# First adaLN mixer of a decoder trunk: the opening norm with tokens on partitions, shift and scale by halves of the features, the first two projections begun on four of eight feature tiles

**Trace summary.** One profiled execution on the slowest core, in us unless ns is written; L12 is line 12 of the kernel. 1 busy time (PEld: TensorE's weight loads), 2 busy tenths in 40 slices (PEclk: granted clock), 3 DMA queues, 4 the chain that ended last, 5 costly groups with the idle time before them and its releaser, 6 DMA issues.

```text
span 1324.2 us, 18961 instructions
## 1 busy us (share of the span) xinstructions
PE 1242.6 (94%) x8045; PEld 709.8 (54%) x8045; DVE 372.5 (28%) x914; ACT 222.0 (17%) x499; POOL 116.2 (9%) x147
## 2 busy tenths in 40 slices
PE   6999999999999999999888999999999999999887
PEld 3444467555555555545445457755555555555444
DVE  3474873411011010111015983331101101011012
ACT  1313442401111110101110024231100101010001
POOL 2002000220030030030000010010000000000000
PEclk9999999999999999999999998999999999999999
DMA  9985687899999999999999772889999999999994
GB/s 363 408 333 148 274 362 286 356 420 428 428 427 426 428 428 429 426 428 428 426 425 406 297 294 101 341 344 411 427 427 427 427 427 428 429 427 427 427 427 202
DMA packets 54809, 502.13 MB, mean 379 GB/s; under 512 B 5104, under 2 KB 6392, under 8 KB 23616
## 3 DMA queue, kind: packets, MB, share of 16 engines
q1 hardware_dynamic: 50832, 493.05, 89.6%
q0 software_dynamic: 2304, 5.11, 1.3%
q10 hardware_dynamic: 1584, 2.69, 0.5%
HBM read 493.47 MB, written 7.36 MB: 378 GB/s over the span
## 4 chain that ended last, share of the span: by engine, by line
PE 70%; DMA 19%; DVE 7%; ACT 2%; issue 1%; SPq 0%; ACTq 0%; DVEq 0%; PEldq 0%
PE B L900 26%; PE B L918 13%; DMA ring<-in_moe_w 11%; PE A L928 7%; DMA both<-in_moe_w 5%; PE A L820 4%; PE B L724 4%; PE B L737 2%; PE B L667 2%; DMA ring<-in_ada_w 2%; PE B L631 2%; DVE work L1571 1%; PE B L620 1%; PE B L1062 1%; DVE work L1262 1%
## 5 line engine op out<-in xcount | busy, mean ns | idle before, releaser
L900 PE MATMUL B<-ring,work 128*64 128x256 f32 x2592 | 308.0, 391 | 10.0 <-DMA ring<-in_moe_w 10.0
L900 PEld LDWEIGHTS B<-ring,work 128*64 128x64 f32 x2592 | 180.4, 135 | 127.0 <-issue 16.6
L918 PE MATMUL B<-ring,work 128*64 128x512 f32 x880 | 199.1, 594 | 5.5 <-DMA ring<-in_moe_w 4.7
L1565 DVE TENSOR_TENSOR work<-work,B 128x256 f32<-128x256 f32 x64 | 39.5, 617 | 570.2 <-PE B L900 564.8
L928 PE MATMUL A<-work 128*128 128x256 f32 x512 | 118.1, 384 | 15.9 <-DVE work L1571 15.9
L918 PEld LDWEIGHTS B<-ring,work 128*64 128x64 f32 x880 | 61.2, 136 | 110.6 <-issue 96.1
L928 PEld LDWEIGHTS A<-work 128*128 128x128 f32 x512 | 94.6, 190 | 35.4 <-issue 23.8
L1990 ACT COPY work<-B 64x512 f32<-64x512 f32 x64 | 37.2, 582 | 449.8 <-PE B L918 449.8
L1571 DVE COPY work<-B 64x512 f32<-64x512 f32 x64 | 43.8, 684 | 196.2 <-PE B L918 196.2
L2267 POOL COPY work<-work 128x512 f32 x60 | 37.0, 617 | 691.8 <-PE B L900 645.3
L1982 ACT ACTIVATE work<-B 128x256 f32<-128x256 f32 x64 | 24.6, 384 | 321.4 <-PE B L900 321.4
(11 more groups left out here) (307 smaller groups left out, 1081.5 us busy)
## 6 DMA issues: line engine op xcount, KB each, us to landing
ring<-in_moe_w SPq DMA_DIRECT2D x136, 2048.0 KB, 25.2
work<-in_moe_w SPq DMA_DIRECT2D x25, 2048.0 KB, 25.9
ring<-in_ada_w SPq DMA_DIRECT2D x24, 2048.0 KB, 19.8
both<-in_moe_w SPq DMA_DIRECT2D x19, 2048.0 KB, 30.4
early<-in_moe_w SPq DMA_DIRECT2D x10, 2048.0 KB, 24.5
ring<-in_ev_w_in SPq DMA_DIRECT2D x6, 2048.0 KB, 16.7
ring<-in_od_w_in SPq DMA_DIRECT2D x4, 2048.0 KB, 17.1
ring<-in_ev_w_out SPq DMA_DIRECT2D x2, 2048.0 KB, 16.9
```

What stands on the lines that cost most here:

```text
L900: ins = pe.matmul((B5, B6)[m][64 * h:64 * h + 64, FH * m:FH * m + FH], xs[:, k, :], w[:, k, :].rearrange("p (q h j) -> p h q j", h=2, j=2) ...
L918: ins = pe.matmul(B7[64 * m:64 * m + 64, :], hidTb[:, k % 2, k // 2, :], w[:, k, 512 * m:512 * m + 512], start=(k == 0), stop=(k == KF - 1))
L1565: dve.tensor_tensor(hid[:, :].rearrange("p (j q) -> p q j", j=2), silu_a[:, 0:FH].rearrange("p (q j) -> p q j", j=2), B6[:, FH:FF].rearran ...
```

**Timings so far.**

- median of 3 runs: 1324.87 us (1324.52 to 1326.47)
- profiled execution, span: 1324.2 us
- TensorE (PE) busy: 1242.6 us, 94%
- VectorE (DVE) busy: 372.5 us, 28%
- ScalarE (ACT) busy: 222.0 us, 17%
- HBM read over the span: 493.47 MB, 378 GB/s
- chain that ended last: PE 70%, DMA 19%, DVE 7%, ACT 2%, issue 1%

**Computes.**

```python
c_act = jax.nn.silu(c)
mod = c_act @ ada_w[l] + ada_b[l]                      # ada_w[l]: 1024 x 6144
sh1, sc1, g1, sh2, sc2, g2 = jnp.split(mod, 6, axis=-1)
h = rms_norm(x) * (1.0 + sc1[:, None, :]) + sh1[:, None, :]
z = h @ w_in                                           # even mixer, 1024 x 3368
aq, ak, av, bq, bk, bv, iq, ik, iw = _split(z, EVEN_SPLIT)
# iq, ik, iw: the indexer; its scores pick the 64 keys of each query
logits = jnp.einsum('bqhd,bsd->bqhs', qi_blk, k_idx, preferred_element_type=F32)
```

**Change tried.** The norm of the first mixer is computed with tokens on partitions: ScalarE squares and sums each row of `x`, VectorE scales the rows, and TensorE transposes the scaled rows (`n0` to `n3`) into `hT` ahead of the transposes of `x` itself; the squares and the sums by matmul are gone. The first four slots of `ada_w` hold, instead of 256 rows of 2048 columns, 512 rows of 1024 columns: shift and scale of features 0 to 511 (half a, slots 0 and 1), and of features 512 to 1023 (half b, slots 2 and 3). The loads are reordered: half a, projection 0, the upper rows of projection 1, half b, the lower rows of projection 1, projection 2, and the next `ada_w` slots after that. TensorE runs projections 0 and 1 (chunks 6 and 0) on feature tiles 0 to 3 as soon as half a is modulated, with the matmuls of half b between them, and then on tiles 4 to 7; projection 1 accumulates in banks of `A4`, which the index logits use after it. The second `ada_w` pass (`ada_rows(0, 1)`) moves from between the two blocks of index logits to behind projection 2. ScalarE's and VectorE's work between the evacuations of projections 0 and 1 stays as it was. The diff, cut to its core (semaphores that were merged, and counts that follow from the new order, are left out):

```diff
-LOADS0 = ([("ada", 0, j) for j in range(4)] + [("in", 0), ("in", 1)] + [("ada", 0, j) for j in range(4, 8)]
-          + [("in", q) for q in range(2, 7)] + [("ada", 0, j) for j in range(8, 12)]
+LOADS0 = ([("ada", 0, 0), ("ada", 0, 1), ("in", 0), ("in", 1), ("ada", 0, 2), ("ada", 0, 3), ("in", 2)]
+          + [("ada", 0, j) for j in range(4, 8)] + [("in", q) for q in range(3, 7)] + [("ada", 0, j) for j in range(8, 12)]
           + [("ada", 1, j) for j in range(4)] + [("out", 0), ("out", 1)])
...
+USED_FIRST = [0, 1, 4, 5, 2, 3]
...
+    if n < 6:
+        return USED_FIRST.index(n)
...
                 w_in, w_out = (a["ev_w_in"], a["ev_w_out"]) if l == 0 else (a["od_w_in"], a["od_w_out"])
                 for q, what in enumerate(LOADS0 if l == 0 else LOADS1):
                     n = q + (0, N_MIX1)[l]
-                    if what[0] == "ada":
+                    if (l, what) == (0, ("in", 2)):
+                        n1, ch = n_of(0, "in", 1), IN0_ORDER[1]
+                        sp.dma_start(slot8(n1)[:, 4:8, :], w_in[0, 512:1024, 512 * ch:512 * ch + 512].rearrange("(k p) n -> p k n", p=P)).then_inc(slot_full[slot(n1)], 16)
+                    if what[0] == "ada" and l == 0 and what[1:] < (0, 4):
+                        half, kh = divmod(what[2], 2)
+                        slot_free(n)
+                        for s_ in range(2):
+                            sp.dma_start(slot4(n)[:, :, 512 * s_:512 * s_ + 512],
+                                         a["ada_w"][0, 512 * kh:512 * kh + 512, 1024 * s_ + 512 * half:1024 * s_ + 512 * half + 512]
+                                         .rearrange("(k p) n -> p k n", p=P)).then_inc(slot_full[slot(n)], 16)
+                    elif what[0] == "ada":
                         r, q4 = divmod(what[2], 4)
                         load(n, slot_rows(n), a["ada_w"][what[1], 256 * q4:256 * q4 + 256, 2048 * r:2048 * r + 2048]
                              .rearrange("(k p) n -> p k n", p=P))
                     elif what[0] == "in":
                         ch = (IN0_ORDER, IN1_ORDER)[l][what[1]]
                         w = min(512, EV_IN - 512 * ch) if l == 0 else 512
+                        if (l, what[1]) == (0, 1):
+                            sp.dma_start(slot8(n)[:, 0:4, :], w_in[0, 0:512, 512 * ch:512 * ch + 512].rearrange("(k p) n -> p k n", p=P)).then_inc(in1_half, 16)
+                            continue
                         load(n, slot8(n)[:, :, 0:w], w_in[0, :, 512 * ch:512 * ch + w].rearrange("(k p) n -> p k n", p=P))
                     elif what[0] == "tab":
                         for b in range(STAGED):
...
+            def ada_first(bank, half, k4):
+
+                n = n_of(0, "ada", 0, 2 * half + k4)
+                full(n)
+                for k in range(4):
+                    for g in range(4):
+                        ins = pe.matmul(bank[32 * g:32 * g + 32, 0:256], crep[:, 4 * k4 + k, :], slot4(n)[:, k, 256 * g:256 * g + 256],
+                                        start=(k4 == 0 and k == 0), stop=(k4 == 1 and k == 3))
+                if k4 == 0:
+                    ins.then_inc(slot_used, 1)
+                else:
+                    ins.then_inc(ada_done, 1)
+                    pe.wait_ge(ada_done, half + 1)
+                    pe.nop().then_inc(tr_done, 1)
+                    pe.nop().then_inc(slot_used, 1)
+
+            def ada_first_columns(half):
+                name = "ab"[half]
+                tr_unit(f"ada0c{name}", [modrow[:, P * b:P * b + P] for b in range(2)], [(tr_ev, U[f"ada0r{name}"] + 1)])
...
-            def project0(ch, n, done):
-
-                full(n)
+            def project0(q, t, half=None):
+
+                ch, n, done = IN0_ORDER[q], n_of(0, "in", q), TT * q + t
                 w = min(512, EV_IN - 512 * ch)
-                for t in range(TT):
-                    if done + t >= 2:
-                        pe.wait_ge(z_ready, done + t - 1)
-                    bank = OB[t]
-                    for k in range(KD):
-                        if done + t == 0 and k == 4:
-                            pe.wait_ge(h_ready, 2)
-                        ins = pe.matmul(bank[:, 0:w], hT[:, k, P * t:P * t + P], slot8(n)[:, k, 0:w],
-                                        start=(k == 0), stop=(k == KD - 1))
+                if q == 1:
+                    pe.wait_ge(par_ready, 1)
+                    pe.wait_ge(in1_half, 16)
+                bank = A4[:, t] if q == 1 else OB[t]
+                if (q, half) != (1, 0):
+                    full(n)
+                if q > 1:
+                    pe.wait_ge(z_ready, done - 3 if q == 2 else done - 1)
+                for k in range(KD) if half is None else range(4 * half, 4 * half + 4):
+                    ins = pe.matmul(bank[:, 0:w], hT[:, k, P * t:P * t + P], slot8(n)[:, k, 0:w],
+                                    start=(k == 0), stop=(k == KD - 1), skip_group_check=True)
+                if half != 0:
                     ins.then_inc(proj_done, 1)
-                pe.wait_ge(proj_done, done + TT)
-                pe.nop().then_inc(slot_used, 1)
...
+            pe.transpose(B4[:, 0:KD], ctmp[:, :], ident[0:KD, 0:KD]).then_inc(c_steps, 1)
+            for t in range(TT):
+                for h in range(2):
+                    tr_unit(f"n{2 * t + h}", [xn[:, t, 512 * h + P * b:512 * h + P * b + P] for b in range(4)], [(x_scaled, t + 1)])
             for t in range(TT):
                 for h in range(2):
                     tr_unit(f"x{2 * t + h}", [htok[:, t, 512 * h + P * b:512 * h + P * b + P] for b in range(4)], [(in_x, 16)])
-            for b in range(4):
-                sum_squares(0, b)
             tr_unit("bias", [brow[:, :]], [(in_brow, 16)])
+            pe.wait_ge(c_steps, C_READY)
+            bank = pass_bank("ada0ra")
+            ada_first(bank, 0, 0)
+            ada_first(bank, 0, 1)
             parameter_rows()
-            pe.wait_ge(c_ready, 1)
-            bank = pass_bank("ada0r0")
-            ada_part(bank, 0, 0, range(6))
-            keep_running(5, A4[:, 3])
-            ada_part(bank, 0, 0, (6, 7))
-            pe.nop().then_inc(tr_done, 1)
-            pe.nop().then_inc(slot_used, 1)
-            ada_columns(0, 0)
-            keep_running(3, A4[:, 3])
+            ada_first_columns(0)
+            keep_running(4, A4[:, 3])
...
             pe.wait_ge(h_ready, 1)
-            for q in range(4):
-                project0(IN0_ORDER[q], n_of(0, "in", q), TT * q)
-                if q == 0:
-                    tr_unit("lam", [s5row[:, :]], [(in_lam, 16 * len(LAM_PARAMS))])
-                if q == 1:
-                    for t in range(TT):
-                        tr_unit(f"idx{t}", [z0[:, t, 3072:3200], z0[:, t, 3200:3328], ikrep[:, t, :]], [(qk_ready, t + 1)])
-                    pe.wait_ge(par_ready, 1)
-                    pe.wait_ge(p5_dt, 1)
-                    index_logits(0)
-                    ada_rows(0, 1)
-                    index_logits(1)
-                if q == 2:
-                    ada_columns(0, 1)
+            project0(0, 0, 0)
+            project0(0, 1, 0)
+            project0(1, 0, 0)
+            bank = pass_bank("ada0rb")
+            ada_first(bank, 1, 0)
+            project0(1, 1, 0)
+            ada_first(bank, 1, 1)
+            ada_first_columns(1)
+            pe.wait_ge(h_ready, 2)
+            project0(0, 0, 1)
+            project0(0, 1, 1)
+            tr_unit("lam", [s5row[:, :]], [(in_lam, 16 * len(LAM_PARAMS))])
+            project0(1, 0, 1)
+            project0(1, 1, 1)
+            for t in range(TT):
+                tr_unit(f"idx{t}", [z0[:, t, 3072:3200], z0[:, t, 3200:3328], ikrep[:, t, :]], [(qk_ready, t + 1)])
+            pe.wait_ge(p5_dt, 1)
+            pe.wait_ge(z_ready, 4)
+            index_logits(0)
+            project0(2, 0)
+            index_logits(1)
+            project0(2, 1)
+            ada_rows(0, 1)
+            project0(3, 0)
+            ada_columns(0, 1)
+            project0(3, 1)
...
+            def first_norm():
+
+                dve.wait_ge(x_sums, 1)
+                ts(rcol[:, :], rcol[:, :], 1.0 / D, EPS, ALU.mult, ALU.add)
+                tell(x_sums)
+                dve.wait_ge(x_roots, 1)
+                link(dve.reciprocal(rcol[:, :], rcol[:, :]))
+                for t in range(TT):
+                    dve.tensor_scalar(xn[:, t, :], htok[:, t, :], rcol[:, t:t + 1], None, ALU.mult).then_inc(x_scaled, 1)
+
+            def first_modulate(h):
+
+                dve.wait_ge(tr_ev, U["ada0c" + "ab"[h]] + 1)
+                sh_sc, bias = (x[:, 0, 0:16].rearrange("p (s h b) -> p s h b", s=2, h=2)[:, :, h] for x in (modc, modb))
+                tt(sh_sc, sh_sc, bias, ALU.add)
+                for k in range(4 * h, 4 * h + 4):
+                    ins = dve.tensor_scalar(hT[:, k, :], hT[:, k, :], modc[:, 0, 8 + k:9 + k], modc[:, 0, k:k + 1], ALU.mult, ALU.add)
+                ins.then_inc(h_ready, 1)
...
-            for b in range(4):
```

(144 more changed lines are left out.)

4 lines of the change are left out of this document (1 added, 3 removed).

**Predicted.** TensorE sets the pace, but the logits hang on a fixed chain behind projection 0. Logits 2 us later, plus 2.5 us for low clock, less some 0.6 us of waits: some 4 us later, 1328.7 us, between 1323.5 and 1333.5.

**After the run.**

| | before | after |
|---|---|---|
| median | 1324.87 us (5 runs, 1321.34 to 1326.47) | 1334.41 us (5 runs, 1331.35 to 1337.36) |
| profiled execution, span | 1324.2 us | 1329.2 us |

The account below looks back on a forecast made before the run.

Parts of the forecast that it names:

- The chain does not move, and is exposed: Between projection 0's end and the index logits: ScalarE and VectorE's 12.9 us chain stays, TensorE idles some 8 us before the logits.
- The end of projection 0 at 48.5 us, 3.4 later than before: TensorE in the first mixer's opening: projection 0 ends at about 48.5 us, not 45.1, putting the logits at about 63.5.
- the sum: TensorE to projection 0's end: start 26.7, then 4.1 and 7.0, half b 3.7, columns 2.9, last half 4.1: about 48.5 us.
- 2.5 us for the low clock in the new gaps: TensorE's new idle gaps in the opening: matmuls at a lower clock, charged 2.5 us; an earlier idle had lost 1.5 us.
- 0.6 us of waits saved behind the logits: Behind the index logits: the same work as before, less some 0.6 us of waits.
- The shift passes through: From the first mixer to the MoE: the mixer ends some 4 us later and the MoE stream shifts with it.
- The strongest way to the other side: Half b's weights used early: projection 0 ends at 43, logits 3 us sooner, 1321.5 us; any faster outcome was given 0.14.

**Why the prediction named the right cause and was too small.**

The prediction said that the change leaves a chain of ScalarE and VectorE between the end of projection 0 and the index logits as it is, that the end of projection 0 comes later, that TensorE then idles ahead of the logits, and that the kernel gets about 4 us slower: 1328.7 us, between 1323.5 and 1333.5. It was slower, mainly for this cause, but by 9.5 us (1324.87 to 1334.41), and by 11.3 us in a second comparison (1322.54 to 1333.8). The time lay 0.9 us above the range. The steps that failed are sizes: how much later projection 0 ends, and what the low clock costs.

- **The chain does not move, and is exposed: held.** It took 12.9 us before (45.13 to 57.99) and 12.7 after (50.11 to 62.80). Projection 1's evacuation waits behind it, and TensorE idled 5.85 us ahead of the logits (put at some 8). With only the exponential and sines of that chain put behind the evacuation, the changed kernel took 1326.56 us, 7.2 less. The same move in the kernel before gave a ratio of 1.0001 (0.9989 to 1.0014): there projection 1 kept TensorE busy for 14 us beside the chain. This pair shows the main cause, the exposed chain. How it came to be exposed is read from the timelines: only 7.1 of projection 1's 14 us are left beside the chain, and the matmuls put ahead of projection 0's second half let the chain start later.
- **The end of projection 0 at 48.5 us, 3.4 later than before: the term that was mis-sized.** It was 50.1 in the first trace and 53.0 in the second. The start was put at 26.7 us and came at 27.9 and 29.1; in both, the way through columns and modulation, with the parameter rows, took 6.0 us where the sum had 5. Behind it, the sum took 4.1 us for the second half, which ran partly at the low clock in the second trace, behind an idle of 1.87 us, and took 5.94; so it did in two further traces, of kernels changed only behind this place. The kernel before stood too late in the sum, too: in its first trace 16 of its `ada_w` matmuls took 3.32 us, in a second trace 1.92, and there its projection 0 ended at 43.7 and not at 45.1. Between the second traces the end of projection 0 is 9.3 us later, not 3.4: begun 6.3 us sooner, plus 10.8 us for half of projection 1 and half b, 2.9 for the columns, 1.7 for the clock, and 0.2 of rest.
- **2.5 us for the low clock in the new gaps: about right in one trace, too little in another.** The price was read from one idle of the kernel before (2.09 us, then 3.32 us for 16 matmuls); in its second trace an idle of 2.22 us in the same place cost nothing (1.92). Behind the idle ahead of the logits, the logits and projection 2's first block lost 0.51 and 1.5 to 1.6 us. With dummy matmuls in that idle the loss was gone, the logits came no sooner, and the kernel gained 1.7 us, within the intervals. The 1.7 us of projection 0's second half come on top.
- **0.6 us of waits saved behind the logits: missed.** From the start of the logits to the end of projection 3 the kernel before took 38.0 us, and the changed kernel with the exponential and sines moved, at the full clock there, 38.2.
- **The shift passes through: held as far as the experts.** Projection 3 ended 5.5 us later in the first pair of traces and 9.9 in the second, and the first expert's matmuls started 5.5 and 9.9 us later. No load kept TensorE waiting between 95 and 330 us.
- **The strongest way to the other side**, half b's weights so early that projection 0 ends at 43 us, did not come. With half b's matmuls run first, TensorE waited 2.65 us for the weights, until 37.65, and projection 0 ended at 49.4; that kernel took 1327.41 us.

What stays open: with the exponential and sines moved, and dummy matmuls in the gaps ahead of the two halves of projection 0, the opening was as early as that of the kernel before (projection 3's end at 98.7 and 98.5 against 98.0 us), and the kernel was still 3.9 to 5.8 us behind in its medians. In its traces the experts start at 236.8 us, later than in two traces of the kernel before (235.8 and 234.4), but no later than in the trace of the kernel before with the same functions moved (236.7), which took as long as the kernel before (ratio 1.0001). Putting the second `ada_w` pass back in its old place on TensorE changed 0.2 us. So these 3.9 to 5.8 us were not located.

**What to carry to other kernels.**

Before work is moved forward on the busiest engine, ask what it runs beside now: work that stands next to a chain of other engines hides that chain, and it must be put elsewhere or the chain started sooner. What has to be early is the operation that starts the longest chain, here the narrow projection 0, not the wider one: in both traces of the changed kernel the logits started 14.6 us after the end of projection 0, and 10.8 us of other work stood between its halves. Take the times of the kernel before from two traces where a few us decide: here one opening was 1.4 us later than the other.

**What the runs showed of the hardware.**

Behind the same idle of 1.87 us, the same 16 matmuls of projection 0 took 4.25 us in one execution, with the granted clock at 1.00 of 2.4 GHz, and 5.94 in another of the same program, with a mean of 0.71. Behind an idle of 5.85 us projection 2's first block took 8.64 us, with the granted clock at 0.66 over 60 to 70 us, and its second block 7.13. The Trainium skill ("TensorE: Matmul & The Clock Gate", "Part 1: The HAM clock gate") has the array at 1.2 GHz when it is idle or cold and at 2.4 GHz when it is busy, and calls the effect variable from run to run; these rows agree.

In the exposed chain ScalarE goes from an exponential to roots, back to an exponential and on to sines, and each of these three changes shows a table load of 1.28 us (at 50.64, 55.24 and 61.18). The last one follows the exponential at once, and the sine starts at 62.47, 0.01 us behind the load's end. The Trainium skill ("ScalarE: Activation LUTs", "What ACT_TABLE_LOAD costs") gives about 1283 ns for the load, which agrees, and about 1380 ns of drain on top for every switch to another set, which does not show here; for this kernel the measurement decides.
